# First mixer: product in six buffers and weight halves reordered; attention keys' compression in eight parts a round

**Profiler page.** How to read it: one execution, slowest core, us unless ns; L and a number is a source line. 1 busy time by engine, 2 the same in 40 slices (tenths; PEclk the granted TensorE clock), 3 DMA queues, 4 the chain that set the end, 5 groups by cost and what they waited for, 6 DMA issues and landing times.

```text
span 2576.9 us, 50921 instructions
## 1 busy us (share of the span) xinstructions
PE 2540.9 (99%) x17819; PEld 2486.6 (96%) x17819; DVE 1371.9 (53%) x2171; ACT 1297.0 (50%) x1983; POOL 826.7 (32%) x848
## 2 busy tenths in 40 slices
PE   8999999999999999999999999999999999999998
PEld 8999999999999889999999999999999997889998
DVE  6444565545565545555554466554555456656543
ACT  5643546536543345653554334553555336645652
POOL 5331343313332323331233144332233213323331
PEclk9999999999999999999999999999999999999999
DMA  4444334444444314444444443443443552224433
GB/s 176 163 155 143 142 135 146 142 151 171 161 146 151 130 35 148 167 143 151 149 146 146 147 162 136 149 153 136 163 146 139 208 178 66 76 74 159 146 139 110
DMA packets 82198, 366.30 MB, mean 142 GB/s; under 512 B 10578, under 2 KB 36882, under 8 KB 44946
## 3 DMA queue, kind: packets, MB, share of 16 engines
q1 hardware_dynamic: 81954, 360.78, 39.7%
q10 hardware_dynamic: 144, 4.19, 0.4%
HBM read 361.98 MB, written 4.92 MB: 142 GB/s over the span
## 4 chain that ended last, share of the span: by engine, by line
PE 97%; POOL 1%; issue 1%; ACT 1%; DVE 1%; DMA 0%; ACTq 0%; DVEq 0%; SPq 0%; POOLq 0%
PE bank L373 85%; PE bank L1124 5%; PE bank L1867 1%; PE bank L1854 1%; PE bank L1922 1%; PE bank L1910 0%; PE bank L1166 0%; PE bank L1889 0%; POOL ssum L554 0%; PE bank L1935 0%; POOL sq L551 0%; PE bank L1893 0%; PE bank L1415 0%; PE bank L383 0%; PE bank L1856 0%
## 5 line engine op out<-in xcount | busy, mean ns | idle before, releaser
L373 PE MATMUL bank<-x_hi,w_hi 128*128 128x320 f32 x3336 | 1037.4, 311 | 3.5 <-DVE w_lo L355 3.5
L373 PE MATMUL bank<-x_lo,w_hi 128*128 128x320 f32 x3336 | 1032.0, 309 | 0.0
L373 PE MATMUL bank<-x_hi,w_lo 128*128 128x320 f32 x3336 | 1031.9, 309 | 0.0
L346 ACT ACTIVATE w_hi<-w_raw 128x1024 fp32r<-128x1024 f32 (+1 forms) x641 | 657.3, 1036 | 732.4 <-PE bank L373 688.4
L355 DVE TENSOR_TENSOR w_lo<-w_raw,w_hi 128x1024 fp32r<-128x1024 f32 (+1 forms) x641 | 835.4, 1340 | 235.9 <-ACT w_hi L346 235.8
L373 PEld LDWEIGHTS bank<-x_hi,w_hi 128*128 128x128 f32 x3336 | 627.3, 188 | 5.9 <-DVE w_lo L355 3.7
L373 PEld LDWEIGHTS bank<-x_hi,w_lo 128*128 128x128 f32 x3336 | 627.3, 188 | 1.3
L373 PEld LDWEIGHTS bank<-x_lo,w_hi 128*128 128x128 f32 x3336 | 627.1, 188 | 0.0
L373 PE MATMUL bank<-h_hi,w_hi 128*128 128x320 f32 x1664 | 517.5, 311 | 7.3 <-POOL h_lo L887 4.8
L373 PE MATMUL bank<-h_hi,w_lo 128*128 128x320 f32 x1664 | 516.2, 310 | 0.0
L373 PE MATMUL bank<-h_lo,w_hi 128*128 128x320 f32 x1664 | 516.1, 310 | 0.0
(11 more groups left out here) (315 smaller groups left out, 1905.4 us busy)
## 6 DMA issues: line engine op xcount, KB each, us to landing
w_raw<-stream SPq DMA_DIRECT2D x289, 1024.0 KB, 4.8
w_raw<-stream SPq DMA_DIRECT2D x32, 768.0 KB, 4.2
page_slot<-pool_cmp SPq DMA_DIRECT2D x128, 64.0 KB, 1.8
n_sel<-pool_sel SPq DMA_DIRECT2D x64, 128.0 KB, 2.2
w_new<-cmp_w ACTq DMA_DIRECT2D x1, 4096.0 KB, 14.9
w_k<-cmp_w SPq DMA_DIRECT2D x8, 256.0 KB, 5.0
w_v<-cmp_w SPq DMA_DIRECT2D x8, 256.0 KB, 4.9
const<-const SPq DMA_DIRECT2D x10, 147.0 KB, 4.6
```

The costliest lines, as they stand in the source:

```text
L346: act.activation(w_hi[:, (2 * n + half) % HALVES, 0:k, :], raw[:, n % RAW, 0:k, P * half:P * half + P], ACT.Copy).then_inc(hi_ready, 2 if ...
L373: mm = pe.matmul(acc, w[:, s, kk, :], a[:, k0 + kk, :], start=(first and kk == 0 and w is w_hi and a is act_hi), stop=(last and kk == k - ...
```

**Timings so far.**

| | us |
|---|---|
| median of 3 runs | 2578.0 |
| lowest, highest | 2576.51, 2579.39 |
| the profiled execution, its own time | 2578.74 |
| its span in the trace | 2576.9 |
| PE busy | 2540.9 (99%) |
| DVE, ACT, POOL busy | 1371.9, 1297.0, 826.7 |
| first mixer (from the norm's first group to its output product's end) | about 258 to 363 |
| attention rounds of the second mixer | about 869 to 971 |

**Reference program.**

```
def _mixer_chunk_mlp(xn, chunk_len, w_in, norm_g, w_s, b_s, w_out):      # the first mixer
    u, v = split(gelu(xn @ w_in), 2)
    v = _rmsnorm(v, norm_g)
    mixed = einsum('gji,bcigd->bcjgd', tril(w_s), chunks(v)) + b_s
    y = u * mixed
    return y @ w_out, v

def _nsa_compress(kf, w1, pe, w2):       # of the fourth mixer: keys of the cached pages, 8 sequences
    for m in range(2):
        hid += einsum('bnpgd,pdh->bngh', sub + pe[rows], w1[rows])       # 1024 cached rows a sequence
    return gelu(hid) @ w2
```

**Modification.** In the first mixer `product` writes one of six tiles (`cm_prod`: the two tiles each of `silu`, `up` and `h`), so product m waits for high and remainder of product m-6 only. DVE makes products 0 and 1 right behind keep 0 and 1, products 2 and 3 behind keep 2 and 3, 4 and 5 behind the split of chunk 6, 6 behind keep 7, and 7 behind take 15. ACT follows with `high`, and splits the two halves of a chunk apart from each other: the second half of the last chunk is the last thing in its stage. In the attention rounds the compression has eight parts of 4 matmuls (`EIGHTHS`), put at eight places of `SWA_ROUND`. No matmul, copy or DMA is added or removed.

```diff
-QUARTERS = tuple(range(0, 33, 8))
+EIGHTHS = tuple(range(0, 33, 4))
...
+            cm_prod = [half[:, f, :] for half in (silu, up, h) for f in range(2)]
...
-                act.activation(h_hi[:, m, :], silu[:, m % 2, :], ACT.Copy).then_inc(cy_hi, 1)
+                act.activation(h_hi[:, m, :], cm_prod[m % 6], ACT.Copy).then_inc(cy_hi, 1)
...
-            act_split(act, n0 + RAW + 6)
+            act_split(act, n0 + RAW + 6, halves=(0,))
             gelu(12)
-            gelu(13)
             high(0)
             high(1)
-            act_split(act, n0 + RAW + 7)
+            act_split(act, n0 + RAW + 6, halves=(1,))
             high(2)
+            high(3)
+            gelu(13)
+            high(4)
+            high(5)
+            act_split(act, n0 + RAW + 7, halves=(0,))
             gelu(14)
-            high(3)
-            high(4)
+            high(6)
             gelu(15)
-            for m in range(5, KT):
-                high(m)
+            high(7)
+            act_split(act, n0 + RAW + 7, halves=(1,))
...
-                if m >= 2:
-                    dve.wait_ge(cy_hi, m - 1)
-                    dve.wait_ge(mixer_ready, st["mixer_base"] + m - 1)
-                dve.tensor_tensor(silu[:, m % 2, :], cm_u[:, m, :], cm_m[:, m, :], ALU.mult).then_inc(cy_ready, 1)
+                if m >= 6:
+                    dve.wait_ge(cy_hi, m - 5)
+                    dve.wait_ge(mixer_ready, st["mixer_base"] + m - 5)
+                dve.tensor_tensor(cm_prod[m % 6], cm_u[:, m, :], cm_m[:, m, :], ALU.mult).then_inc(cy_ready, 1)
...
             take(14)
-            keep(6)
-            keep(7)
-            product(4)
+            for m in (6, 7):
+                keep(m)
+            product(6)
             take(15)
-            for m in range(5, KT):
-                product(m)
+            product(7)
             dve_split(dve, n0 + RAW + 7)
...
-            ("next", 0, "scores mask"), ("next", 1, "scores"), (2, "hold"), (0, "past"), (0, "turn copies"), (1, "turn"),
-            (2, "turn"), (1, "past"),
+            ("next", 0, "scores mask"), ("next", 1, "scores"), (2, "hold"), (0, "past"), (0, "turn copies"), (1, "past"), (1, "turn"),
+            (2, "turn"), (2, "past"),
...
-            (2, "values"), ("next", 0, "scale"), ("next", 1, "total"), ("next", 2, "total"), (2, "outs"),
+            (2, "values"), (7, "past"), ("next", 0, "scale"), ("next", 1, "total"), ("next", 2, "total"), (2, "outs"),
```

More of the change, by code:

```diff
@@ L851, in dve_cm_in @@
                     scales()
-            keep(0)
-            keep(1)
+            for m in (0, 1):
+                keep(m)
+            for m in (0, 1):
+                product(m)
             take(12)
-            keep(2)
-            keep(3)
+            for m in (2, 3):
+                keep(m)
+            for m in (2, 3):
+                product(m)
             take(13)
-            keep(4)
-            keep(5)
+            for m in (4, 5):
+                keep(m)
             dve_split(dve, n0 + RAW + 6)
-            for m in range(4):
+            for m in (4, 5):
                 product(m)
             take(14)
-            keep(6)
-            keep(7)
-            product(4)
+            for m in (6, 7):
+                keep(m)
+            product(6)
             take(15)
-            for m in range(5, KT):
-                product(m)
+            product(7)
             dve_split(dve, n0 + RAW + 7)
@@ L886, in pool_cm_in @@
                 pool.wait_ge(cy_hi, m + 1)
-                pool.tensor_tensor(h_lo[:, m, :], silu[:, m % 2, :], h_hi[:, m, :].bitcast(F32), ALU.subtract)\
+                pool.tensor_tensor(h_lo[:, m, :], cm_prod[m % 6], h_hi[:, m, :].bitcast(F32), ALU.subtract)\
                     .then_inc(mixer_ready, 1)
@@ L1260, in program @@
         SWA_ROUND = (
-            ("next", 0, "scores mask"), ("next", 1, "scores"), (2, "hold"), (0, "past"), (0, "turn copies"), (1, "turn"),
-            (2, "turn"), (1, "past"),
-            ("next", 0, "negate"), (0, "values"), ("next", 2, "scores"), (2, "past"), ("next", 2, "relay"), (1, "copies"), ("next", 1, "mask"),
-            (1, "values"), (3, "past"), ("next", 1, "negate"), (2, "copies"), ("next", 2, "mask"),
+            ("next", 0, "scores mask"), ("next", 1, "scores"), (2, "hold"), (0, "past"), (0, "turn copies"), (1, "past"), (1, "turn"),
+            (2, "turn"), (2, "past"),
+            ("next", 0, "negate"), (0, "values"), (3, "past"), ("next", 2, "scores"), (4, "past"), ("next", 2, "relay"), (1, "copies"), ("next", 1, "mask"),
+            (1, "values"), (5, "past"), (6, "past"), ("next", 1, "negate"), (2, "copies"), ("next", 2, "mask"),
             (0, "outs"), ("next", 0, "exps"), ("next", 2, "negate"), (0, "remainder"), (1, "outs"),
             ("next", 0, "total"), ("next", 1, "exps"), ("next", 2, "exps"),
-            (2, "values"), ("next", 0, "scale"), ("next", 1, "total"), ("next", 2, "total"), (2, "outs"),
+            (2, "values"), (7, "past"), ("next", 0, "scale"), ("next", 1, "total"), ("next", 2, "total"), (2, "outs"),
             ("next", 1, "scale"), ("next", 2, "scale"), (1, "remainder"), (2, "remainder"))
@@ L1361, in key @@
                         pe.wait_ge(key_held, b)
-                mm = compress(pe, bank[0], w1_k, b % 2, part, QUARTERS)
-                if part == len(QUARTERS) - 2:
+                mm = compress(pe, bank[0], w1_k, b % 2, part, EIGHTHS)
+                if part == PARTS - 1:
                     mm.then_inc(key_made, 1)
@@ L1367, in first_half @@
                 pe.wait_ge(evacuated, st["g0"] + 9)
-                for part in range(2):
+                for part in range(PARTS // 2):
                     key(0, part)
             pe_in_turning(pe, st, swa_turns, between={1: turn_values}, fill=first_half)
-            for part in range(2, 4):
+            for part in range(PARTS // 2, PARTS):
                 key(0, part)
```

**Predicted.** PE bounds the kernel (97% of the chain), so only its idle or low-clock time can go. Gains of 8.2 us in the mixer and 5.2 in the rounds sum to 13.4: 2578.0 - 13.4 = 2564.6 us, range 2561 to 2569.

**Effect.** Run time went down by 0.58%.

The changed kernel takes 2563.81 us (median of 4 runs, 2563.03 to 2563.95). The kernel before, run beside it on the same chip, takes 2578.68 (2576.51 to 2579.39). The ratio is 0.9942, interval [0.993, 0.9954]: 14.9 us less, where 13.4 were predicted. The forecast of 2564.6 is 0.8 us off.

What follows compares the result with a forecast made beforehand.

Steps and rivals of the forecast that it cites:

- The mixer: First mixer's output product: 9.5 us lost before, a 1.3 stall left at the eighth tile, so 8.2 us gained.
- remainder 7: POOL's remainder of the eighth product tile: starts about 320.85, takes 1.83 beside DVE's split, ready at 322.7.
- Cause of the mixer's loss: First mixer: waits come from the two product tiles, each product waiting for ACT and POOL on the one two before.
- The cover of the last half: Last chunk's second half, first mixer: done by about 323.5, needed by PE at 330.3, cover 6 us.
- The rounds: Attention rounds: two PE waits go, 0.74 us a round over six rounds, plus 0.8 in the last: 5.2 us.
- no idle time put down to `past_z` or to the turned copies: Sign in the attention rounds that both copy waits went, with start-to-start 12.0 us instead of 12.76.
- The clock behind the rounds: Low clock after the 1.18 us idle before the output product: left unchanged; 1.5 us is the bound if it goes.
- better on both sides: Rival: remainder of tile 7 not slowed (1.0) and no clock fall behind the rounds (1.5): 2562.1 us, chance 0.15.
- the clock falls at tile 7: Rival: the one wait in the first mixer still drops PE's clock, costing 1.5 a stretch: 2567.6 us, chance 0.10.
- the rounds keep their length: Rival: attention rounds stay 12.76 us because another chain is as long as PE's: 2569.8 us, chance 0.06.
- the mixer's loss stays: Rival: a high part waits in ACT's list, last three tiles still come in sequence: 2572.8 us, chance 0.05.
- slower: Rival: short parts with waits between drop the clock in the attention rounds: 2584.2 us, chance 0.02.

Runs made afterwards that it cites:

- split_first: Changed kernel with DVE's first half of the last chunk's split moved ahead of take 15: 2562.29 us, ratio 0.9936.
- two_tiles: Changed kernel with the product back in the two tiles of silu, new order kept: 2564.09 us, ratio 0.9944.
- old_order: Changed kernel with six tiles kept but ACT's and DVE's lists in the order of before: 2570.76 us, ratio 0.997.
- parts_behind: Changed kernel with the rounds' second part put behind the transposes of units 1 and 2: 2564.26 us, ratio 0.9943.

**Why the prediction was right.**

- **What bounds the kernel**: right. The span fell by what PE's idle rows and its low clock gave back (14.86 of 15.0). That 2564.6 came within 0.8 us is in part luck: the gain was 1.5 larger than the sum, and the kernel before measured 0.7 slower beside the change than the 2578.0 that the sum was taken from.
- **The mixer, 8.2 predicted, 8.75 measured.** The mechanism was right: seven tiles in time, one wait at the eighth, and no fall of the clock there. The term that was mis-sized is remainder 7. I took 1.83, the longest row; it took 1.28. Its start was forecast well (320.85 against 320.81). The rule of the Trainium skill, SBUF — State Buffer, "SBUF: two separate sides", gave 8.4 and comes nearer: DVE's half split ended at 320.15 + 1.22 = 321.37, and 0.88 from there would be 322.25, where POOL was done at 320.81 + 1.28 = 322.09. POOL lost 0.40 and DVE's first half nothing (1.22, as long as without POOL beside it), which fits with DVE holding the port. POOL's end 0.16 earlier than the whole wait would allow does not fit exactly. The other two collisions miss by as much: remainder 6 in `split_first` overlapped the split by 0.56 and lost 0.41, DVE's second half overlapped remainder 7 by 0.38 and lost 0.23. So each time the later one lost the overlap less 0.15 to 0.16; why not all of it stays open. The 0.55 by which remainder 7 was shorter is the whole error: it takes PE's stall from 1.3 to 0.75, and 0.73 came out.
- **Cause of the mixer's loss**: half right. The text named the two tiles; the order of the lists, with the queue behind ACT's split, was the larger cause (`two_tiles`, `old_order`). The sum did not suffer, since the change does both.
- **The cover of the last half**: right; no wait for `w_lo` appeared in the output product.
- **The rounds, 5.2 predicted, 6.04 measured.** Right in kind: both waits went from the rounds. The sign "no idle time put down to `past_z` or to the turned copies" failed at the ends, by the 0.31 of the first key and the 0.18 of the last round. A round gave 0.84 instead of 0.74. Taken apart by the rows: scores and wait took 903.50 - 901.75 = 1.75 and take 905.03 - 903.86 = 1.17, so 0.58 went where the sum had the idle row's 0.41; the six transposes and their wait took 906.39 - 905.36 = 1.03 and take 0.22 + 0.44 = 0.66, so 0.37 instead of 0.33. That is 0.95, and 0.84 came out. The 0.11 between is a balance: from start to start in PE's timelines the key's parts take 7.79 a round instead of 7.56, 0.06 for each of the four more, where I had set 0 and 0.025 as the other end; the samples' scores (L1396 and L1397) take 0.39 instead of 0.50. The mis-sized term is thus the key's wait, costed at its idle row alone. The rest is the last round: 1.11 instead of 0.8, since the transposes behind its first part became shorter as well, 0.22 + 0.43 instead of 0.95 with no idle row there before, which the sum had left out.
- **The clock behind the rounds**: left as it was, and it was so in this profile. That it does not always fall was not foreseen.
- **Rivals**: "better on both sides" put the remainder at 1.0 and gave 2562.1; it took 1.28, between that and the forecast's 1.83, and in this profile the clock did fall, so the forecast stayed nearer. No sign of "the clock falls at tile 7", "the rounds keep their length", "the mixer's loss stays" or "slower".

**What to carry to other kernels.**

Where tiles come late at a stage's border, look first at what stands ahead of them in the engine's list: an instruction that waits for the engine that bounds the kernel holds everything behind it, and a new order of the lists gave more here (nearly all of 8.75 us) than more buffers (at most 1.7). A short wait on the bounding engine can cost more than its idle row (0.58 us for 0.41, 0.37 for 0.21), and a piece of independent work of about 1 us put right there removed it, for 0.45 and 0.40 us net. When DVE's and POOL's long element-wise instructions on SBUF fall beside each other on the path, move the one that has slack.

**What the runs showed of the hardware.**

- The same PE instructions with the same idle times before it (0.18, 0.31 and 1.18 us) were followed by the lower clock level in the changed kernel's profile and by the upper one in `parts_behind`'s. The price is about 1.6 us. What decides is not shown.
- With five idle matmuls in the gap of 1.18 us the clock was at the upper level behind it in both profiles that had them (in 2 of 11 without), and the output product was not delayed (1.67 us behind the last values, 1.66 without).
- A remainder on POOL that starts 0.66 us after a DVE split of 1.22 us takes 1.28 instead of 0.88, and the split takes its usual 1.22. A split that starts 0.38 before such a remainder ends takes 1.46 instead of 1.23. With remainder 6 in `split_first` (1.29 instead of 0.88) these are three collisions, and in each the later one paid.
